# Scans of a hybrid attention/mLSTM layer: the last rotary key projection, the rotary sums on GpSimd, and the request for the gate weights, moved

## The diff under test

Three things are moved; no arithmetic is added or taken away. In the order of the projections, those of block 4 become `q`, `stk`, `q`, `kr`, `stq` instead of `kr`, `q`, `stk`, `q`, `stq`. GpSimd no longer adds the rotary products right behind the square of the second query half, but in a later scan step, once both have been passed, and behind that step's weighing. GpSimd asks for the attention's gate weights (`WBb`, 1 MB) as its first instruction of the stage instead of after projection 5, and no longer waits there for the rotary table.

```diff
@@ -834,9 +834,10 @@
 
     projA = [("kv", 0, 0), ("kr", 0, 0), ("stk", 0, 0), ("kv", 1, 0)]
     for b in range(1, 5):
-        projA += [("kr", b, 0), ("q", b, 0), ("stk", b, 0), ("q", b, 1)]
         if b < 4:
-            projA.append(("kv", b + 1, 0))
+            projA += [("kr", b, 0), ("q", b, 0), ("stk", b, 0), ("q", b, 1), ("kv", b + 1, 0)]
+        else:
+            projA += [("q", b, 0), ("stk", b, 0), ("q", b, 1), ("kr", b, 0)]
         projA.append(("stq", b, 0))
         if b == 1:
             projA.append(("row", 0, 0))
@@ -960,12 +961,15 @@
                     if kind == "q" and b >= 2:
                         e.wait_ge(t_pj, pno["stq", b - 1, 0] + 1)
                     eng.tensor_tensor(out=sq[:, c, 0:N], in0=raw_of(c, b)[:, 0:N], in1=raw_of(c, b)[:, 0:N], op=ALU.mult).then_inc(p_sq, 1)
-                    if kind == "q" and f == 1:
-                        e.wait_ge(v_rope, b)
-                        e.wait_ge(v_pj, pfree[pno["kr", b, 0]][1])
-                        e.wait_ge(p_sq, n_sq("q", b))
-                        eng.tensor_tensor(out=Kh[0][64:96, t0:t0 + N], in0=rtm[0][64:96, :], in1=rtm[1][64:96, :], op=ALU.add).then_inc(p_rope, 1)
-                        e.wait_ge(p_rope, b)
+
+            def rotary(b, weighed):
+                t0, N = BLOCKS[b]
+                e.wait_ge(p_vw, weighed)
+                e.wait_ge(v_rope, b)
+                e.wait_ge(v_pj, pfree[pno["kr", b, 0]][1])
+                e.wait_ge(p_sq, n_sq("q", b))
+                eng.tensor_tensor(out=Kh[0][64:96, t0:t0 + N], in0=rtm[0][64:96, :], in1=rtm[1][64:96, :], op=ALU.add).then_inc(p_rope, 1)
+                e.wait_ge(p_rope, b)
 
             def attention_weights(i):
 
@@ -977,19 +981,21 @@
                 else:
                     eng.dma_start(out=wq[:], in_=wqb_d).then_inc(d_wq, 16)
 
+            eng.dma_start(out=WBb[:], in_=win_v[:, :, C_ZA:C_ZA + 512]).then_inc(d_watt, 16)
+            summed = 0
             for what, n in plan():
                 if what == "state":
                     if 0 < n < NC - 1:
                         weigh(n + 1)
+                    if summed < 4 and pno["kr", summed + 1, 0] < done and pno["q", summed + 1, 1] < done:
+                        summed += 1
+                        rotary(summed, n + 2)
                 elif what == "proj":
                     if n == 3:
                         weigh(0)
                         weigh(1)
                     project(n)
-                    if n == 5:
-                        for a in range(2):
-                            e.wait_ge(d_rope[a], 16)
-                        eng.dma_start(out=WBb[:], in_=win_v[:, :, C_ZA:C_ZA + 512]).then_inc(d_watt, 16)
+                    done = n + 1
                     if n == len(projA) + 2:
                         e.wait_ge(t_pj, len(projA))
                         eng.dma_start(out=WBa[:], in_=win_v[:, :, C_OM:C_OM + 512]).then_inc(d_wom, 16)
```

## The program it belongs to

```python
def stream_tensors(u, w_in, g_qa, w_qb, g_kva, w_kvb, ...):
    p = u @ w_in
    q_a, kv_a, k_r, z_a, x_m, o_m, z_m = jnp.split(p, SPLITS, axis=-1)
    mla = mla_project(q_a, kv_a, k_r, g_qa, w_qb, g_kva, w_kvb)   # rms_norm(q_a), rms_norm(kv_a), then w_qb, w_kvb
    mls = mlstm_inputs(x_m, conv_w, conv_b, w_mq, w_mk, w_mv, w_gate, b_gate)
    return mla, mls, (z_a, o_m, z_m)

def rope2d(x, cos, sin):
    xs = x.reshape(x.shape[:-1] + (2, 2, ROPE_FREQS)).astype(jnp.float32)
    x1, x2 = xs[..., 0, :], xs[..., 1, :]
    out = jnp.stack([x1 * cos - x2 * sin, x2 * cos + x1 * sin], axis=-2)
    return out.reshape(x.shape).astype(x.dtype)

# hybrid_layer
kr = rope2d(kr, cos, sin)
att = block_attention(qn, qr, concatenate([kn_c, kn]), concatenate([kr_c, kr]), concatenate([v_c, v]))
h_f, _ = mlstm_chunkwise(q, k, vm, *gf, st_f)
h_b, _ = mlstm_chunkwise(*map(flip_t, (q, k, vm, *gb)), st_b)
y = mixer_output(att, z_a, h_f + flip_t(h_b), o_m, xc, z_m, mh_g, skip, w_out)
h_new = layer_norm(ALPHA * h + gate * y) * ln_g + ln_b
```

## Baseline

| | |
|---|---|
| time before, median of 3 runs | 606.25 us |
| the profiled execution: its time, its span | 605.89 us, 603.3 us |
| spans of the 8 cores | 596.3 to 603.4 us |
| granted clock, core 0 and core 1 | 0.976 and 0.991 |
| scans, all stages of the plan above | about 120 to 286 us |

### Its profile

How to read it: one execution, slowest core, us unless ns; L and a number is a source line. 1 busy time by engine, 2 the same in 40 slices (tenths; PEclk the granted TensorE clock), 3 DMA queues, 4 the chain that set the end, 5 groups by cost and what they waited for, 6 DMA issues and landing times.

```text
span 603.3 us, 16457 instructions; the slowest of 8 cores (596.3 to 603.4 us)
## 1 busy us (share of the span) xinstructions
PE 537.9 (89%) x5531; PEld 317.3 (53%) x5531; DVE 432.5 (72%) x1154; ACT 447.4 (74%) x667; POOL 292.2 (48%) x307
## 2 busy tenths in 40 slices
PE   0289899888979999999899999999999999999985
PEld 0155455654546555655466655655555555555542
DVE  1655777457886647678687756777878887787786
ACT  2055666646766656666599999999999999999963
POOL 5000378834655232222023568766667666666614
PEclk9969899978999999999999999999999999999998
DMA  8999773814006440000156721211242222112123
GB/s 168 214 158 236 214 124 47 234 36 71 1 2 102 87 70 3 1 2 1 37 107 145 143 97 48 71 38 53 90 142 72 71 73 81 53 45 72 36 71 139
DMA packets 33664, 52.11 MB, mean 86 GB/s; under 512 B 2696, under 2 KB 24208, under 8 KB 33456
## 3 DMA queue, kind: packets, MB, share of 16 engines
q1 hardware_dynamic: 23712, 36.80, 20.4%
q0 software_dynamic: 9872, 14.27, 15.8%
HBM read 51.16 MB, written 10.49 MB: 102 GB/s over the span
## 4 chain that ended last, share of the span: by engine, by line
PE 36%; ACT 10%; issue 2%; DVE 2%; DVEq 0%; ACTq 0%
PE pair L1808 15%; ACT PT L1880 9%; PE pair L1832 9%; PE pair L1824 8%; PE pair L1785 2%; PE pair L1768 1%; PE pair L1764 0%; DVE uT L2038 0%; DVE uT L1938 0%; DVE Qh L1929 0%; DVE st6o L2030 0%; DVEq L1577 0%; ACTq L36 0%; DVE rope L2038 0%; ACT L1874 0%
## 5 line engine op out<-in xcount | busy, mean ns | idle before, releaser
L1880 ACT ACTIVATE PT<-pair 128x1024 bf16<-128x1024 f32 x245 | 236.8, 1036 | 4.7 <-PE pair L1808 3.6
L1808 PE MATMUL pair<-Qh,Kn 128*128 128x512 bf16 x432 | 128.3, 378 | 3.1 <-ACT PT L1880 1.6
L1824 PEld LDWEIGHTS pair<-VA,PT 128*128 128x128 bf16 x1960 | 87.2, 97 | 45.0 <-issue 0.7
L1824 PE MATMUL pair<-VA,PT 128*128 128x65 bf16 x1960 | 95.3, 193 | 0.0
L949 POOL TENSOR_TENSOR Vw<-Vtm,wt 128x516 bf16<-128x516 bf16 x36 | 37.8, 1053 | 76.5 <-PE pair L1103 71.3
L1832 PE MATMUL pair<-wout,ycatT 128*128 128x512 bf16 x256 | 71.1, 379 | 0.0
L1183 ACT ACTIVATE Cs<-Cst,Et 128x129 bf16<-128x129 f32 x128 | 40.8, 394 | 8.9 <-DVE Cst L1287 8.8
L1880 ACT ACTIVATE wkv<-pair 128x1024 bf16<-128x1024 f32 x43 | 44.8, 1042 | 0.9 <-PE pair L1808 0.4
L1287 DVE SCALAR_TENSOR_TENSOR Cst<-Cst,Et,pair 128x129 f32<-128x129 f32 x136 | 38.1, 342 | 10.3 <-PE pair L1093 10.2
L1808 PE MATMUL pair<-Qh,Kh 128*128 128x512 bf16 x144 | 42.6, 378 | 2.2 <-PEq L923 1.1
L1808 PEld LDWEIGHTS pair<-Qh,Kn 128*128 128x128 bf16 x432 | 32.5, 97 | 22.3 <-issue 6.1
(11 more groups left out here) (289 smaller groups left out, 1155.6 us busy)
## 6 DMA issues: line engine op xcount, KB each, us to landing
ycatT<-w_ada POOLq DMA_DIRECT2D x6, 1024.0 KB, 22.1
extra<-x SPq DMA_DIRECT2D x6, 512.0 KB, 9.6
Kh<-x SPq DMA_DIRECT2D x6, 512.0 KB, 10.9
out<-uT SPq DMA_DIRECT2D x12, 256.0 KB, 2.5
uT<-x SPq DMA_DIRECT2D x10, 256.0 KB, 3.4
out<-xcT SPq DMA_DIRECT2D x10, 256.0 KB, 2.4
qnT<-x SPq DMA_DIRECT2D x4, 512.0 KB, 6.7
WBb<-w_in POOLq DMA_DIRECT2D x2, 1024.0 KB, 10.0
```

The source lines that it names most:

```text
L1808: m = eng.matmul(SC[pair_no(g)][:, 512 * k:512 * k + 512], lhsT=KA[hp][a][:, kt * 128:kt * 128 + 128], rhs=Qh[a], start=True, stop=True)
L1824: m = eng.matmul(ACC[:, t, 0:65], lhsT=PT[slot_no(g)][:, k, 128 * t:128 * t + 128], rhs=VA[:, kt, 2 * hp + a, 0:65], start=(kt == 0 and t ...
L1880: eng.activation(out=PT[slot_no(g)].rearrange("p k t -> p (k t)"), in_=SC[pair_no(g)][:], func=AF.Exp, scale=ATT_SCALE).then_inc(a_exp, 1)
```

## Timing with the edit

New time over old: 0.9965, so close to no change.

| | before | after |
|---|---|---|
| time, median of 7 runs | 606.0 us | 603.7 us |
| ratio of the times | | 0.9965 (95% interval 0.9949 to 0.9981) |
| spans of the 8 cores, profiled execution | 596.3 to 603.4 us | 596.4 to 601.4 us |

The change saves 0.35%, some 2.1 us. That is within 2%, and about half of what was forecast. The ratio leaves out one run of the kernel before, which took 671 us in a slower state of the chip.

The account below looks back on a forecast made before the run. The prediction took TensorE to bound the scans, from 120 to 286 us. It summed 1.5 + 1.9 + 1.7 - 1.0 = 4.1 us off 606.25, about 602.1 us, with a range of 598.5 to 606.8 us.

Parts of the forecast that it names:

- the first hole: TensorE's 1.9 us wait for GpSimd's weighed values around 142 us; moving the rotary sum behind the weighing should save 1.5 us.
- The step on the clock: Granted clock below 1 around both waits for GpSimd, 1.7, 0.5 and 1.2 us of full-speed time; half returning saves 1.7 us.
- The step on the waits: TensorE's two waits for GpSimd in the scans: 1.5 us and 1.9 us saved, less 1.0 us allowed for new small waits.
- new waits: Allowance for new small waits in the scans, 1 us, subtracted from the predicted saving.
- its way to the slower side: Late sums delay VectorE's rotary products, holding a projection bank; a microsecond at each of four blocks plus clock, about 611 us.
- the second hole: TensorE's 2.9 us wait for a GpSimd square before the last query statistics; rotary key matmuls there should save 1.9 us.
- The early request: Gate weights requested earlier on GpSimd: frees it for about a microsecond ahead of the first hole; no separate term in the sum.

## Looking back

### Why the prediction was right in direction and in range, and twice too large in gain

The forecast was 602.1 us, 4.1 us off; measured were 603.7 us against 606.0, with a ratio of 0.9965 (some 2.1 us). It named two holes, waits of TensorE for GpSimd: 1.9 us for the weighed values around 142 us, and 2.9 us for the last squares, ahead of the last query statistics. Both were there and both closed. Its sum was wrong in two terms that partly cancelled.

**The main cause of the gain is clock.** Before, the clock of TensorE fell to its lower level behind the two holes on five of eight cores (0.83 granted from 140 to 150 us, a second fall around 175 to 185 us). After, it stayed at 1.00 from 140 to 190 us on all eight. On the five cores the stretch from just ahead of the first hole to the last weighing of values (around 280 us) shrank from 142.5 to 140.3 us; on the three whose clock had not fallen it grew from 139.2 to 140.3 us. When the old order was kept and the holes were filled with matmuls that nobody reads, the stretch was 138.9 us on every core and the kernel took 0.9935 of the time before (0.9915 to 0.9955). GpSimd's values and squares came no earlier there; TensorE was only kept at work.

**The step on the clock was too small.** The forecast read 3.4 us of lost clock from the slices around the holes and took half of it, 1.7 us, as given back, without a reason for the half. One fall cost 1.7 us (141.3 against 139.6 us, on cores of one kernel with the fall and without it), and two cost 3.3 us (142.5 against 139.2). All of it came back. That all of it counts in the time rests on the slowest core: in the profiled execution before it was one of those with falls. The Trainium skill, in "TensorE: Matmul & The Clock Gate", section "What's actually happening", says that the clock is gated by how busy TensorE has been lately, between 1.2 and 2.4 GHz; the runs here agree, with 0.50 granted from 146 to 148 us behind the first hole on core 0, and 1.00 where the hole was filled.

```profile
146.00:148.00 2.00, 1.78 (x6) 0.81 (x6) 1.50 (x3) 1.28 (x4) 0.17 (x1) 0.50 0.07 8
```

(Core 0 before, a slice of 2 us; the third number from the end is the clock.)

**The step on the waits had the wrong sign.** The forecast took 1.5 us off the first hole and 1.9 us off the second, and allowed 1.0 us for new waits: 2.4 us net. The wait for the weighed values did go from 1.9 to 0.2 us, and the wait for the last squares from 2.9 us to nothing. But waits for VectorE's rotary products rose from 0.7 to 4.1 us, for its masked scores from 1.6 to 2.3 us, and for ScalarE from 1.5 to 2.8 us. In all, TensorE waited 8.5 us in the stretch before, on a core without a fall, and 9.4 us after. The stretch on such cores grew by 1.1 us. So the sum should have read 3.3 us of clock less 1.1 us of waits, which is 2.2 us; measured were 2.1 us by the ratio. That the time lies so near the forecast is luck in part: the gain of waits, which did not come, stood in for clock that the forecast had left out.

**Where the new waits come from.** The forecast had this as its way to the slower side, VectorE late with the rotary products and holding a bank, and put it at a microsecond a block; it allowed 1 us for it in the sum. It happened on three blocks, for 0.9, 1.7 and 1.6 us. What it lacked is that VectorE's normalisations are slow beside GpSimd: 0.74 us with GpSimd idle or nearly so, 1.27 to 1.75 us where they overlap by 0.9 us or more. With the scan step no longer held by the first hole, they run just where GpSimd squares, weighs and adds; in all they took 14.6 to 14.7 us instead of 12.4 to 13.2. With the rotary sums alone moved, nothing was gained (ratio 1.0006): the first hole went, 2.5 us of waits for VectorE came, the second hole grew to 3.1 to 3.3 us, and the clock fell behind it on all eight cores; the normalisations took 14.5 us. With the sums put back and only the new order and the early request kept, the stretch without a fall was 139.6 us, 0.6 us less than with them, and the normalisations took 12.2 to 13.0 us. Cutting VectorE's rotary products to an eighth gave 1.9 us of that stretch in the changed kernel and 1.0 us in the one before, so VectorE does hold it more than it did; but removing 2.7 us of the waits for it did not bring 2.7 us, and ScalarE's wait grew. How much of the added 1.1 us is the collision with GpSimd alone was not isolated.

**The new order at the last block and the moved sums each remove one fall.** With the order and the early request, and the old place of the sums, the ratio was 0.9978 (0.9962 to 0.9995), and no clock fell behind the second hole. The moved sums remove the fall behind the first hole, and the two parts together bring 0.9965 (0.9949 to 0.9981). The intervals overlap; the stretch parts them: on the cores with falls it went from 142.5 us to 141.3 us with the new order, and to 140.3 us with the sums moved as well. The sums alone brought nothing (1.0006), as they left a fall on all eight cores.

**The early request.** That it would free GpSimd ahead of the first hole did not show. With the request alone put back behind projection 5, the changed kernel stands at 0.9963 of the time before (0.9945 to 0.9981), and the stretch is 139.8 to 139.9 us instead of 140.0 to 140.3.

### What to carry to other kernels

When TensorE is the engine that a stage is bound by, price a hole in it by its length and by the clock behind it, core by core: compare cores of one run that have the hole with and without the fall. A wait that is taken from one engine is only gained if the next one in the loop has room; look at that engine's busy share and at which of its instructions will now run beside GpSimd. If the hole can't be closed, a few matmuls that nobody reads can be worth as much as moving the work or more: here 0.9935 (0.9915 to 0.9955) against 0.9965 (0.9949 to 0.9981).

### What the runs showed of the hardware that was not expected

A hole of the same 1.9 us let the clock fall on some cores and not on others: on five of eight before, on four of eight with only the sums put back. One fall cost 1.7 us, nearly as much as the hole. A shorter hole can do it too: in the changed kernel with VectorE's rotary products cut to an eighth, a wait of 1.4 us for ScalarE let the clock fall on one core of eight, again for 1.7 us. What sets these cores apart from the others is open. The fall does not need the transfer of the gate weights beside it: with the request made early and the sums in their old place, core 7 fell to 0.83 from 140 to 150 us, with 2 GB/s of traffic.

The length of VectorE's normalisation depends on what GpSimd does beside it, by a factor of about two (0.74 against 1.27 to 1.75 us), so moving work on GpSimd by one or two microseconds changed VectorE's total for the same normalisations from 12.4 to 14.6 us.
